# Two-layer hybrid decoder trunk with experts: order of remainders, last down products and transposes between the stages

### What is the reference?

```python
def reference(...):
    # layer 0
    x = x + _mixer_ab(_rmsnorm(x, norm_mix[0]), positions, w_in_ab, fgate_bias, w_out_ab)   # two kinds of attention
    x = x + _swiglu(_rmsnorm(x, norm_ffn[0]), w_gate_ffn, w_up_ffn, w_down_ffn)             # 1024 -> 2816 -> 1024
    # layer 1
    h = _rmsnorm(x, norm_mix[1])
    q, f_logit, i_in, g = split(h @ w_in_c, 4)                # 4 x 1024 columns
    f = lb + (1 - lb) * sigmoid(f_logit); k = 1 - f           # per head, 8 heads of 128
    o = _hgrn2_chunkwise(q * 128**-0.5, k, i_in, log(f))      # gated linear recurrence, chunks of 64
    x = x + (_rmsnorm(o, gnorm) * silu(g)) @ w_out_c
    h = _rmsnorm(x, norm_ffn[1])
    # router: top 2 of 8 experts, gates by softmax over the two; expert e: 1024 -> 3584 -> 1024
    x = x + sum_e combine[:, e] * _swiglu(h, w_gate_moe[e], w_up_moe[e], w_down_moe[e])
    return _rmsnorm(x, norm_final)
```

### Which lines change?

Seven places are changed, and no computing instruction is added or removed. In the last two groups of the dense layer's down products, the order is 20 (0,0), transposes of the last hidden rows, 20 (1,0) (0,1) (1,1), then 21 (0,0) (1,0) (0,1). VectorE's remainder of the second chunk of the mixer's first projection stands behind the first two residual sums. In the recurrence's first half, the remainder of chunk ("c", 4, 0) moves from level 4 to level 5, and `gates_of(1)` from level 5 to level 6. The transposes of the second half of the head outputs stand inside the output projection's first half. The router's second transposes stand before k = 2 instead of k = 4, and TensorE waits for their evacuations one at a time. `gained(1)` (X times the gain row) stands behind the choice of the experts.

```diff
@@ -600,6 +600,10 @@
                     for t, last in enumerate(token_product(key, half, [acc[2 * t + c][:, :] for t in range(T)], 0, 0)):
                         if half:
                             last.then_inc(sem("acc_full"), 1)
+                        if half == 0 and c == 1 and t == 0:
+                            pe.wait_ge(sem("hgrn_ready"), 2)
+                            transposed_part(XN, "hgrn_out", range(KD // 4, KD // 2))
+                            rest.extend(("hgrn_out", j) for j in range(KD // 4, KD // 2))
                         if half == c == 1 and t == 0:
                             pe.wait_ge(sem("acc_free"), 10)
                             transposed_part(X, "ffn1", range(KD // 4))
@@ -623,11 +627,11 @@
                 other_rows()
                 ps, b = claim(key)
                 for k in range(KD):
-                    if k == KD // 2 and rows:
+                    if k == 2 and rows:
                         pe.wait_ge(sem("acc_free"), 12)
                         transposed_part(X, rows, range(KD // 4, KD // 2))
-                        for j in range(KD // 4, KD // 2):
-                            evacuated(pe, (rows, j))
+                    if k >= KD // 2 and k % 2 == 0 and rows:
+                        evacuated(pe, (rows, k // 2))
                     for m in range(2):
                         for v in (HTH, HTL):
                             last = nc.tensor.matmul(ps[0:NE, 0:SEQ], narrow[:, m, k, :], v[:, k, :],
@@ -764,12 +768,10 @@
                 if 0 < g < FG - 1:
                     down_steps(g - 1, [(t, c) for t in range(T) for c in range(2)])
             last_two = FG - 2, FG - 1
-            down_steps(last_two[0], [(0, 0), (1, 0)])
+            down_steps(last_two[0], [(0, 0)])
             hidden_rows(FG - 1)
-            down_steps(last_two[0], [(0, 1)])
-            down_steps(last_two[1], [(0, 0), (1, 0)])
-            down_steps(last_two[0], [(1, 1)])
-            down_steps(last_two[1], [(0, 1)])
+            down_steps(last_two[0], [(1, 0), (0, 1), (1, 1)])
+            down_steps(last_two[1], [(0, 0), (1, 0), (0, 1)])
             pe.wait_ge(sem("acc_free"), 6)
             transposed_part(X, "mix1", range(KD // 4))
             down_steps(last_two[1], [(1, 1)])
@@ -874,9 +876,6 @@
             for j in range(KD // 4):
                 evacuated(pe, ("hgrn_out", j))
             out_rows("oc", 0, 4)
-            pe.wait_ge(sem("hgrn_ready"), 2)
-            transposed_part(XN, "hgrn_out", range(KD // 4, KD // 2))
-            rest.extend(("hgrn_out", j) for j in range(KD // 4, KD // 2))
             out_rows("oc", 1, 4)
 
 
@@ -1729,9 +1728,9 @@
                     if g < FG - 1:
                         low("ff", g + 1, 1)
                     low("ff", g, 2)
-            low("c", C_ORDER[0], 1)
             sums = [(sem("ffn_sums"), n + 1) for n in range(3)] + [(sem("down_used"), FG)]
             residual(sums, which=range(2))
+            low("c", C_ORDER[0], 1)
             evacuate_T("mix1", gain["mix1"], range(KD // 4))
             residual(sums, which=range(2, 4))
             evacuate_T("mix1", gain["mix1"], range(KD // 4, KD // 2))
@@ -1850,8 +1849,9 @@
                     low("c", 1, 1)
                 if n == 4:
                     rows_scaled(1)
+                if n == 5:
                     low("c", 4, 0)
-                if n == 5:
+                if n == 6:
                     gates_of(1)
                 if n == 7:
                     low("c", 4, 1)
@@ -1905,8 +1905,6 @@
             evacuate_T("ffn1", gain["ffn1"], range(KD // 4))
             residual(oc_sums, which=range(2, 4))
             evacuate_T("ffn1", gain["ffn1"], range(KD // 4, KD // 2))
-            dve.wait_ge(sem("acc_free"), 12)
-            gained(1)
             part_root("ffn1")
             rs, rs_all = root_of("ffn1")[0], root_of("ffn1")[1].unsqueeze(2)
             nc.vector.tensor_copy(combine[:, :, 1, :], rs_all.to_broadcast([P, T, 2 * NE + 1]))
@@ -1936,6 +1934,8 @@
             last.then_inc(sem("chosen_ready"), 1)
             nc.vector.tensor_tensor(route[:, :, 32:33], route[:, :, 9:10], route[:, :, 8:9], ALU.subtract)\
                 .then_inc(sem("top_gap"), 1)
+            dve.wait_ge(sem("acc_free"), 12)
+            gained(1)
 
 
             dve.wait_ge(sem("chosen_ready"), 1)
```

### What does the profiler show before the change?

One profiled execution on the slowest core, in us unless ns is written; L12 is line 12 of the kernel. 1 busy time (PEld: TensorE's weight loads), 2 busy tenths in 40 slices (PEclk: granted clock), 3 DMA queues, 4 the chain that ended last, 5 costly groups with the idle time before them and its releaser, 6 DMA issues. The chain is left out here.

```text
span 1551.9 us, 18642 instructions
## 1 busy us (share of the span) xinstructions
PE 1480.4 (95%) x7651; PEld 1239.7 (80%) x7651; DVE 1176.8 (76%) x1071; ACT 978.8 (63%) x847; POOL 8.0 (1%) x12
## 2 busy tenths in 40 slices
PE   4988999998999899999999999999999999999995
PEld 4776788887988688888888888888888888888884
DVE  4566455445766698889888889889889889888983
ACT  4445544435346487777677777777677778677772
POOL 1000000000000000000000000000000000000000
PEclk9999999999999999999999999999999999999998
DMA  9332365553334399999999999999999999999971
GB/s 314 109 136 82 98 224 176 188 192 129 139 136 141 117 356 389 341 375 359 334 378 362 342 354 372 339 357 364 349 359 372 338 352 377 359 333 369 366 274 43
DMA packets 149150, 430.46 MB, mean 277 GB/s; under 512 B 9865, under 2 KB 32698, under 8 KB 149050
## 3 DMA queue, kind: packets, MB, share of 16 engines
q1 hardware_dynamic: 146128, 426.80, 75.4%
q10 hardware_dynamic: 2930, 2.39, 0.5%
HBM read 428.11 MB, written 1.05 MB: 277 GB/s over the span
## 5 line engine op out<-in xcount | busy, mean ns | idle before, releaser
L1886 DVE TENSOR_TENSOR hi_lo_e<-raw,hi_lo_e 128x2048 fp32r<-128x2048 f32 x168 | 383.0, 2289 | 93.8 <-ACT hi_lo_e L1387 92.9
L1886 DVE TENSOR_TENSOR hi_lo<-raw,hi_lo 128x2048 fp32r<-128x2048 f32 x168 | 381.1, 2286 | 27.9 <-ACT hi_lo L1387 27.8
L1387 ACT ACTIVATE hi_lo_e<-raw 128x2048 fp32r<-128x2048 f32 x168 | 321.9, 1918 | 115.8 <-PE work L523 67.6
L1387 ACT ACTIVATE hi_lo<-raw 128x2048 fp32r<-128x2048 f32 x168 | 321.9, 1918 | 95.1 <-PE work L523 62.9
L521 PE MATMUL work<-hi_lo,xt 128*128 128x512 f32 x776 | 307.9, 397 | 1.4 <-ACT A L1181 1.0
L523 PE MATMUL work<-hi_lo,xt 128*128 128x512 f32 x776 | 302.9, 390 | 0.0
L522 PE MATMUL work<-hi_lo,xt 128*128 128x512 f32 x776 | 302.6, 390 | 0.0
L344 DVE TENSOR_TENSOR hi_lo<-raw,hi_lo 128x2048 fp32r<-128x2048 f32 x69 | 157.7, 2290 | 123.5 <-ACT hi_lo L338 123.4
L338 ACT ACTIVATE hi_lo<-raw 128x2048 fp32r<-128x2048 f32 x69 | 131.5, 1911 | 86.3 <-PE acc L523 49.7
L521 PEld LDWEIGHTS work<-hi_lo,xt 128*128 128x128 f32 x776 | 145.9, 188 | 31.0 <-ACT A L1181 1.3
L523 PEld LDWEIGHTS work<-hi_lo,xt 128*128 128x128 f32 x776 | 145.7, 188 | 30.7
(11 more groups left out here) (277 smaller groups left out, 1835.6 us busy)
## 6 DMA issues: line engine op xcount, KB each, us to landing
raw<-in_w_gate_moe SPq DMA_DIRECT2D x112, 1024.0 KB, 6.6
raw<-in_w_up_moe SPq DMA_DIRECT2D x112, 1024.0 KB, 7.2
raw<-in_w_down_moe SPq DMA_DIRECT2D x112, 1024.0 KB, 7.1
raw<-in_w_in_c SPq DMA_DIRECT2D x32, 512.0 KB, 4.4
raw<-in_w_in_ab SPq DMA_DIRECT2D x24, 512.0 KB, 9.0
raw<-in_w_gate_ffn SPq DMA_DIRECT2D x22, 512.0 KB, 3.7
raw<-in_w_up_ffn SPq DMA_DIRECT2D x22, 512.0 KB, 4.8
raw<-in_w_down_ffn SPq DMA_DIRECT2D x22, 512.0 KB, 4.2
```

The lines of the kernel that those rows point to most:

```text
L1387: nc.scalar.activation(ring_slot(c)[0], raw[:, raw_slot(c), :], ACT.Copy).then_inc(sem("split_hi"), 1)
L1886: nc.vector.tensor_tensor(low_, raw[:, raw_slot(c), :], high_.bitcast(F32), ALU.subtract).then_inc(sem("split_lo"), 1)
```

### How long did it take before?

| | |
|---|---|
| median of three runs | 1554.28 us (1553.55 to 1555.17) |
| the profiled execution: its time, its span | 1553.76 us, 1551.9 us |
| TensorE matmul busy | 1480.4 us, 95% |
| VectorE busy | 1176.8 us, 76% |
| ScalarE busy | 978.8 us, 63% |
| HBM traffic | 430.46 MB, 277 GB/s over the span |
| mean granted TensorE clock | 0.988 of full |

### Did it help?

Faster: a run takes 0.9% less time than it did.

The changed kernel takes 1540.33 us (median of four runs, 1540.05 to 1540.45), the kernel before 1554.05 us (four runs). The ratio is 0.991, with a 95% interval of 0.9893 to 0.9928. Faster by 13.7 us was measured, and faster by 12.3 us (1554.28 to 1542.0) was forecast; the range was 1539.0 to 1546.5.

A forecast was written before the change was run, and what follows sets the result against it. TensorE was taken to bound the kernel before and after the change. Savings of 5.5 + 3.8 + 1.9 + 1.6 = 12.8 us, a little lost to new short waits, gave 1542.0 us, range 1539.0 to 1546.5.

The forecast's parts named there:

- a wait ahead of the experts counts in full: Stages before the experts: TensorE is busy 988.46 of 1005 us among the experts, so a removed wait comes off the end.
- The strongest way to slower: Recurrence levels 7 and 8 wait as long as level 6 did, transfers pace the experts, kernel takes 1556 us; slower 0.015.
- End of the dense layer: Dense layer's end: waits of 0.83 and 4.22 us go, slow matmuls give 1.8, new idle costs 1.4; 5.5 us saved.
- The step's reason for the order: Dense layer's end: one more down product stands between the last sum of column half 0 and the transposes.
- Recurrence: Level 6: the 2.43 us wait and 1.4 us of slow matmuls go, moved work fits between levels 6 and 8; 3.8 us.
- Output projection: Output projection: transposes are ready just in time inside the first half, so the 1.88 us wait goes; 1.9 us summed.
- Router: Router: the 2.28 us wait shrinks to about 0.7, `gained(1)` fits in VectorE's wait for the ranks; 1.6 us.
- new short waits: Whole kernel: a little of the 12.8 us sum is expected to be lost to them; forecast 1542.0 us.

### Why was the prediction right?

The cause of the 13.7 us is that TensorE lost most of its five waits ahead of the experts, 10.2 us in all, and with two of them a stretch at half clock (about 3.3 us); the experts' stage then starts 13.0 us earlier and takes as long as before.

**That a wait ahead of the experts counts in full**, because TensorE bounds their stage, was the ground of the whole sum, and it held. From the last product of the tokens' gather to the end it is 1009.8 us before and 1009.5 after, and in 955 us of the experts' stage TensorE is busy for 955.00 us in both traces. These are the windows of the kernel before and of the changed one; the last three columns are the granted clock, the busy share of the DMA engines, and GB/s:

```profile
558.00:1513.00 955.00, 955.00 (x4470) 796.83 (x4469) 835.61 (x532) 702.23 (x488) 0.00 (x0) 1.00 0.96 356
545.00:1500.00 955.00, 955.00 (x4470) 796.81 (x4469) 835.78 (x532) 702.71 (x488) 0.00 (x0) 1.00 0.97 356
```

A DMA share of 0.96 looks like a bound and is none here, for no matmul waits. The strongest way to slower, that transfers pace the experts and eat the savings, thereby falls, and so does its other half, new waits at the two levels of the recurrence behind the moved work: there are none.

**End of the dense layer: forecast 5.5 us, measured 5.90.** The step said that with VectorE's remainder of the mixer's second chunk behind the residual sums and with the new order of the down products, TensorE's waits of 0.83 and 4.22 us go, that slow matmuls behind the second give 1.8 us, and that 1.4 us of idle time comes new. Both waits went. The slow matmuls had cost 1.6 us by the granted clock, and the new idle time is 0.99 us.

The step's reason for the order was wrong. It said that one more product now stands between the last sum of column half 0 and the transposes of X. The diff shows one fewer there: before, 20 (1,1) and 21 (0,1), now 21 (0,1) alone. What the order does is two other things. Three products and not one stand between the transposes of the last hidden rows and the first product of group 21 that needs them, and the 0.83 us wait is gone. And the last product of group 20 (token half 1, column half 1) frees the slot that the mixer's second chunk is rounded into. With the old order of the down products alone put back, ScalarE rounds that chunk 3.8 us later, the 0.83 us wait is back, VectorE's remainder ends later, the evacuations behind it make TensorE wait 2.38 us ahead of the mixer's first matmul, and the stage is 4.01 us longer (kernel 1544.45 us); there is no wait for X, with two products between the sum and the transposes as with one. With the remainder alone back ahead of the sums, a wait of 1.51 us returns, the stage is 1.61 us longer and the kernel took 1541.93 us. So the forecast of this part came out near, but not for the reason that it gave for the order, which does more for the gain than the remainder's place.

**Recurrence: forecast 3.8 us, measured 3.96.** The step said that a remainder of 2.29 us stood in front of the multiplies for which level 6 waited 2.43 us, that it and `gates_of(1)` fit one level later, and that the matmuls behind the wait had been slow by 1.4 us. With both back in their old places the wait returned with 2.43 us, and the stage was 3.96 us longer (kernel 1545.07 us). More than the 2.29 us stood in front of the multiplies: VectorE was also idle for 2.56 us until ScalarE had the high part of that chunk, and the multiplies now fill this time. With `gates_of(1)` alone back one level, level 7 waited 0.36 us, the stage was 0.40 us longer and the kernel took 1541.15 us, which leaves the other 3.6 us for the remainder.

**Output projection: forecast 1.9 us, measured 2.13.** The head outputs were ready in time for the transposes inside the first half, as the step said. With the transposes back behind it a wait of 1.88 us returned and the stage was 2.13 us longer (kernel 1542.29 us), with the granted clock at 1.00 behind the wait. The 0.25 us on top is no clock: matmuls of 0.39 us start 0.23 us apart, so the wait's bracket begins 0.16 us after the next start would have been due, and the second matmul behind the wait starts 0.31 us after the first.

**Router: forecast 1.6 us, measured 1.68.** TensorE's wait of 2.28 us ahead of the router's product was to shrink to 0.7 and shrank to 0.47 us. With `gained(1)` alone put back TensorE waited 1.12 and not 0.50 us for the router's logits and the stage grew by 0.57 us. The kernel then took 1540.71 us (1540.09 to 1541.85), which by itself would not show it. That it fits into VectorE's wait for the ranks is seen in the changed kernel, where 0.56 us of that wait are left behind it:

```profile
520.21 1.22 DVE L1891 TENSOR_TENSOR XN<-X,gain_row 128x1024 f32<-128x1024 f32 x1
521.99 0.18 DVE L1944 SCALAR_TENSOR_TENSOR rank_of<-work,route 128x16 f32<-128x16 f32 x1 [0.56 <-PE work L899]
```

The earlier transposes and the separate waits for their evacuations were not put back by themselves, so how the shorter wait is shared between them is open.

**The steps that missed** are the reason for the order of the down products, as said above, and the last: the terms added up to 12.8 us, and 0.5 us was taken off for new short waits, which gave 1542.0. They did not come; the one new wait, of 0.99 us, was in the sum already. The terms measured 13.67 us, 0.9 above their sum, and a forecast at the plain sum, 1541.5 us, would have been nearer.

How much of this is the clock: the waits that went, less the one that came, are 0.83 + 4.22 - 0.99 + 2.43 + 1.88 + (2.28 - 0.47) = 10.2 us. Of the other 3.5 us of the 13.67, about 3.3 are matmuls at a lower clock in the kernel before. Its windows show it, with the granted clock in the third column from the end:

```profile
369.60:373.40 3.80, 3.80 (x14) 3.31 (x15) 2.22 (x5) 2.89 (x8) 0.00 (x0) 0.57 0.76 267
...
427.20:429.00 1.80, 1.80 (x35) 1.74 (x36) 1.80 (x6) 0.00 (x0) 0.00 (x0) 0.76 0.91 319
429.00:431.40 2.40, 2.40 (x13) 2.40 (x13) 2.14 (x5) 0.14 (x1) 0.00 (x0) 0.50 0.50 186
```

3.8 x 0.43 + 1.8 x 0.24 + 2.4 x 0.50 = 3.3 us, an estimate that TensorE's busy time bears out, which fell by 3.1 us. Behind the waits of 1.88 us and of 0.99 us, and behind one of 1.51 us with the remainder back ahead of the sums, the clock stayed at 1.00. The Trainium skill's page "TensorE: Matmul & The Clock Gate", section "What's actually happening", puts it so: "the default state is throttled, and activity releases the throttle". The traces agree in that the clock falls behind TensorE's waits of 2.43 and 4.22 us, to 0.50 of full, and is back at 1.00 a few us later while matmuls run.

### What carries over to other kernels?

Where one engine is busy throughout the stage that follows, price a wait ahead of it in full, and read the matmuls behind the wait too: here two waits of 2.4 and 4.2 us cost another 1.6 us each. When preparation for the next stage stands in front of the sums that close this one, look at both orders, that of the engine that prepares and that of the products that free its buffer: putting either back alone cost 1.6 and 4.0 us of the 5.9. When a task in an engine's stream waits for another engine, its price is that wait and not only its own length: here 2.56 us in front of 2.29. Count the products on each side of a wait in the order as written, in both kernels. And where every wait in a sum has been read from a row, and room for the moved work has been found, a deduction for waits that nobody has named needs a row too: here it made 0.5 us of the 1.4 us by which the forecast gain (12.3 us) fell short of the measured one.

### What did the runs show of the hardware that was not expected?

A wait of 2.38 us made more loss than its length: with the old order of the down products put back, TensorE ran its first matmuls behind the wait at full clock, from 371.24 us until about 372.5, and then for 2.4 us and more at 0.50 (373.0 to 375.4 us). In the kernel before, behind 4.22 us, the granted clock was 0.68 in the first 1.4 us and 0.50 in the next 2.4, and behind 2.43 us it was 1.00 in the first 0.8 us and 0.57 and 0.50 behind that. So the low clock need not begin where the wait ends, and matmuls that start fast behind a wait are no sign that the clock has held.

Not every wait was followed by it. In the kernel before, a wait of 2.28 us ahead of the router's product had 4.9 us at a granted clock of 1.00 behind it, in which TensorE was busy for 2.3 us. Only then, behind waits of 0.51 and 2.13 us with few matmuls between them, did the clock fall:

```profile
533.30:536.00 2.70, 1.79 (x11) 1.72 (x11) 0.83 (x6) 0.21 (x1) 0.00 (x0) 0.62 0.00 0
536.00:538.00 2.00, 2.00 (x10) 2.00 (x11) 1.82 (x13) 0.00 (x0) 0.00 (x0) 0.50 0.02 4
```

The changed kernel shows the same there (0.66 from 520.2 to 523.0 us, 0.50 from 523.0 to 527.0), so this stretch is no part of the difference. It is a low clock that the change left in place.
